# Hyena filters: 64-row low products and a new order in the long convolutions

## The chip, the core and the metric
One core of a Trainium2 chip runs the whole program as one launch. The metric is the device time of one execution in microseconds, lower is better. The core has TensorE (PE: matrix products, with weight loads shown as PEld), VectorE (DVE), ScalarE (ACT), GpSimd (POOL) and SyncE (SP, which issues DMAs). Each engine runs its own instruction list in order; they wait for each other on semaphores.

## The reference
The reference is four transformer-like layers on 512 positions of 1024 channels, in float32: a layer of latent attention, a layer with a Hyena mixer, each followed by a mixture of experts, and two further layers with a retention and convolution mixer and a gated feed-forward part. The change touches the Hyena mixer only:

```python
def bidir_long_conv(u, h_fwd, h_bwd, bias):
    k2 = jnp.concatenate([h_fwd, zeros((1, D)), h_bwd[:0:-1]], axis=0)
    y = irfft(rfft(u, n=2 * L, axis=1) * rfft(k2, axis=0)[None], n=2 * L, axis=1)[:, :L]
    return y + u * bias
...
    hdn = jnp.sin(f3 * (hdn @ w3 + b3))                        # L x 64
    h = (hdn @ w4).reshape(L, HYENA_ORDER, 2, D_MODEL)         # filters, forward and backward
    h = h * decay[:, None, None, :]
    filt = h / (jnp.sum(jnp.abs(h), axis=0, keepdims=True) + EPS)
...
    x1, x2, v = jnp.split(u, 3, axis=-1)
    z = v
    for o, gate in enumerate((x1, x2)):
        z = gate * bidir_long_conv(z, filt[:, o, 0], filt[:, o, 1], filt_bias[o])
    return z @ w_out
```

So each of two orders makes filters from a hidden layer of width 64, normalises them by their summed size, and convolves 1024 channels over 512 positions in both directions; here that is done with a transform written as products with cosine and sine tables.

## The kernel before
The kernel is a list of phases, each with its own block of instructions for every engine and a barrier at its end. Float32 products that must be accurate are done with operands split into a high and a low part (type F32R), each product being a sum of high and low terms.

**`phase_hyena_in`** computes the input projection (12 units `u` of 256 output channels, three F32R products for each tile of 128x128 weights, by `split_matmul`, lines 220 to 222) and, beside it, the hidden layer of the filters and the sizes by which they are divided. The hidden layer stands twice, in partitions 0 to 63 and again in 64 to 127. `hidden_high` is its high part on all 128 partitions. `hidden_low` holds the low part in partitions 0 to 63 (VectorE, line 1822) and zeros in 64 to 127 (ScalarE, line 1769, semaphore `hidden_zero`). The weights `w4` come in pieces, stacked in the same way: high part on top, low part below. One product of the stack with `hidden_high` over 128 rows thus gives two terms at once, and one with `hidden_low` the third. `size_tile` issues this pair 32 times (8 pieces of 4 tiles, lines 1709 and 1710), between the products of units 4 to 11; ScalarE takes absolute values of each tile, VectorE sums them.

**`phase_long_convs`** works through 8 chunks `i` (2 orders, 4 chunks of 256 channels). TensorE's list for a middle chunk is, in this order:

1. the spectrum of z: `transform(Z, which, ...)` for cosine and sine, 32 records (a plain F32 product of 256 columns is shown as two records);
2. `flip_weights(i + 1)`: four transposes of the next chunk's filter weights;
3. `inverse(i - 2)`: the inverse transform of the chunk before the last;
4. `filters(i + 1)`: the next chunk's filters in token-major form, all in F32R; the first tile (j = 0) with four products for each sign, 256 wide (line 1918), the other three tiles with a high and a low product, 512 wide, both signs at once (lines 1922, 1923);
5. the first half of the K transform (spectrum of the filters), `flip_z(i + 1)` (eight transposes of the next z), and the second half of the K transform.

The eight PSUM banks are two halves, `Z` (banks 0 to 3) and `K` (banks 4 to 7); the filters of the next chunk use the Z half once VectorE has read the z spectrum (`u_done`). ScalarE copies half of every spectrum (`odds`), the flipped z (`z_tokens`) and the high part of the flipped weights (`weights_high`). VectorE does the butterflies that finish the spectra, the complex multiplication (`multiply`), the low part of the weights (`weights_low`), the gating of chunk i - 2, the pairs for the inverse, the decay of the next filters (`filter_decay`, line 2050) and the weight sums. Chunk 0 has a piece of its own ahead of the loop: z flip, half the z spectrum, weight flip, the other half, `filters(0, 4)`.

Of the kernel before, what the change touches and what calls it, by code (L numbers as in the profile page):

```python
# [1633 lines left out]
def phase_hyena_in(nc, m, ph, ring, d, following):  # L1634
# [5 lines left out]
    with ExitStack() as ctx:  # L1640
        block, s, stale = ph.open(ctx, *NORM_SEMS, "v", "read_out", "conv", "pads", "here", "tables", "fv",
                                  "layer_sum", "arg", "sine", "decay", "w4_0", "w4_1", "w4_high", "w4_low",
                                  "hidden_high", "hidden_low", "hidden_zero", "tiles", "absed", "normed")
        w1 = on_chip(nc, ctx, "w1", [FILTER_EMB, P], F32)
# [9 lines left out]
        w4_raw, w4_here = (whole, a), (s.w4_0, s.w4_1)  # L1654

        top, bottom = slice(0, FILTER_WIDTH), slice(FILTER_WIDTH, P)

# [31 lines left out]
        @block.tensor  # L1689
        def _(pe):  # L1690
            norm_pe(nc, pe, m, s)
            pe.wait_ge(s.here, 64)
            nc.tensor.matmul(m.psum[:, 6, :], w1[:, :], zT, start=True, stop=True).then_inc(s.layer_sum, 1)
            pe.wait_ge(s.root, 1)
            h_ready = h_tiles(pe, s)

            def size_tile(p, q):

                x, at = 4 * p + q, slice(q * P, q * P + P)
                if x == 0:  # L1700
                    pe.wait_ge(s.arg, 3)
                    pe.wait_ge(s.hidden_low, 1)
                    pe.wait_ge(s.hidden_zero, 1)
                if q == 0:
                    pe.wait_ge(s.w4_low, p + 1)
                if x >= 2:
                    pe.wait_ge(s.absed, x - 1)
                out = m.psum[:, 6 + x % 2, :]
                nc.tensor.matmul(out, stack[:, p % 2, at], m.hidden_high[:, :], start=True, stop=False)
                nc.tensor.matmul(out, stack[:, p % 2, at], m.hidden_low[:, :], start=False, stop=True).then_inc(s.tiles, 1)  # L1710

            for u in range(n):
                if u >= 3:
                    pe.wait_ge(s.read_out, u - 2)
                w = [x.rearrange("p (k m) -> p k m", k=KC) for x in ring.parts(pe, u)]
                for i in range(2 * KC):
                    j, k = (i % 2, i // 2) if u == 0 else (i // KC, i % KC)
                    if u == 0 and j == 0:
                        h_ready(k)
                    mm = split_matmul(nc, m.psum[:, banks(u)[j], :], [x[:, k, j * P:(j + 1) * P] for x in w],  # L1720
                                      [x[:, k, :] for x in m.Hs], k == 0, k == KC - 1)
                    if u >= lag and i % 4 == 1:
                        size_tile(u - lag, i // 4)
                mm.then_inc(ring.used, 1)
                if u < 2:
                    pe.wait_ge(s.sine, u + 1)
                    nc.tensor.matmul(m.psum[:, 6, :], w23[:, u, :], hdn[0:FILTER_WIDTH, :], start=True, stop=True)\
                        .then_inc(s.layer_sum, 1)

        @block.scalar  # L1730
        def _(act):
# [17 lines left out]
            for u in range(n):  # L1749
# [16 lines left out]
                if u == 1:  # L1766
                    act.wait_ge(s.sine, 3)
                    copy(m.hidden_high[:, :], hdn[:, :]).then_inc(s.hidden_high, 1)
                    copy(m.hidden_low[bottom, :], hdn[bottom, :], scale=0.0).then_inc(s.hidden_zero, 1)
                if u == 3:  # L1770
                    act.wait_ge(s.hidden_low, 1)
                    act.wait_ge(s.hidden_zero, 1)
                    first_tiles(m.hidden_high, 0)
                    first_tiles(m.hidden_low, 2)
# [8 lines left out]
        def _(dve):  # L1783
# [14 lines left out]
            ring.make_low_beside(dve)  # L1798
            argument(0)
            for u in range(n):  # L1800
                dve.wait_ge(s.read_out, u + 1)
# [18 lines left out]
                if p == 0:  # L1820
                    dve.wait_ge(s.hidden_high, 1)
                    low_part(nc, m.hidden_low[top, :], hdn[top, :], m.hidden_high[top, :]).then_inc(s.hidden_low, 1)
                if 0 <= p < pieces:
# [16 lines left out]
def phase_long_convs(nc, m, ph, ring, d):  # L1840
# [13 lines left out]
    with ExitStack() as ctx:  # L1854
# [35 lines left out]
        def _(pe):  # L1890
# [10 lines left out]
            def flip_z(i):  # L1901

                if i >= per_order:
                    pe.wait_ge(s.gated, 2 * (i - per_order + 1))
                for j in range(TT):
                    for c in range(2):
# [3 lines left out]

            def filters(i, first):

                w, halves = stacks[i % 2], [stacks[i % 2][:, x * N:x * N + N] for x in range(2)]
                pe.wait_ge(s.w_low, i + 1)
                for sign in range(2):
                    for x, weights in enumerate((halves[sign], halves[1 - sign])):
                        for part in range(2):
                            nc.tensor.matmul(m.psum[:, first, sign * N:sign * N + N], m.first[:, x + 2 * part, :], weights,
                                             start=(x + part == 0), stop=(x + part == 2))
                for j in range(1, TT):  # L1920
                    at, out = slice(j * P, j * P + P), m.psum[:, first + j, :]
                    nc.tensor.matmul(out, m.hidden_high[:, at], w, start=True, stop=False)
                    mm = nc.tensor.matmul(out, m.hidden_low[:, at], w, start=False, stop=True)
                    if j % 2:
                        mm.then_inc(s.raw, 1)

            def transform(out, which, src, done):
# [9 lines left out]
                mm.then_inc(done, 1)  # L1937

            def inverse(i, first):

# [9 lines left out]
            flip_z(0)  # L1950
            pe.wait_ge(s.z_out, 1)
            transform(Z, 0, vt, s.u_sums)
            flip_weights(0)
            transform(Z, 1, vt, s.u_sums)
            filters(0, 4)
            for i in range(chunks):
                if i:
                    pe.wait_ge(s.z_out, i + 1)
                    pe.wait_ge(s.filtered, 2 * i + 2)
                    for which in range(2):  # L1960
                        transform(Z, which, vt, s.u_sums)
                    pe.wait_ge(s.k_done, 2 * i)
# [6 lines left out]
                if i + 1 < chunks:  # L1969
                    pe.wait_ge(s.u_done, 2 * i + 2)  # L1970
                    filters(i + 1, 0)
                if i >= 2:
                    pe.wait_ge(s.gated, 2 * (i - 1))
                transform(K, 0, As[i % 2][:, 0, :, :], s.k_sums)
                if i + 1 < chunks:
                    pe.wait_ge(s.filtered, 2 * (i + 1) + 1)
                    flip_z(i + 1)
                transform(K, 1, As[i % 2][:, 1, :, :], s.k_sums)
# [5 lines left out]
        def _(act):  # L1984
# [16 lines left out]
            z_tokens(0)  # L2001
            odds(0, s.u_sums, Z, s.u_odd, 0)
            weights_high(0)
            odds(0, s.u_sums, Z, s.u_odd, 1)
            for i in range(chunks):
                if i:
                    act.wait_ge(s.k_done, 2 * i)
                    for which in range(2):
                        odds(i, s.u_sums, Z, s.u_odd, which)
                if i + 1 < chunks:  # L2010
                    weights_high(i + 1)
                act.wait_ge(s.u_done, 2 * i + 2)
                odds(i, s.k_sums, K, s.k_odd, 0)
                if i + 1 < chunks:
                    z_tokens(i + 1)
                odds(i, s.k_sums, K, s.k_odd, 1)

        @block.vector
        def _(dve):
# [21 lines left out]

            def filter_decay(i, first):

                dve.wait_ge(decay_here[i % 2], 16 * (i // 2 + 1))
                if i >= 2:
                    dve.wait_ge(s.pairs, 2 * (i - 1))
                for half in range(2):
                    at = slice(2 * half, 2 * half + 2)
                    dve.wait_ge(s.raw, 2 * i + half + 1)
                    tt(As[i % 2][:, :, at, :].rearrange("p s j n -> p j s n"),  # L2050
                       m.psum[:, first + 2 * half:first + 2 * half + 2, :].rearrange("p j (s n) -> p j s n", s=2),
                       decays[i % 2][:, at, :].unsqueeze(2).broadcast_to([P, 2, 2, N]), ALU.mult).then_inc(s.filtered, 1)

# [41 lines left out]
            weight_sums(0)  # L2095
            weights_low(0)
            weight_sums(1)
            for which in range(2):
                butterflies(0, Z, F, which, s.u_odd, s.u_done)
            filter_decay(0, 4)  # L2100
            for i in range(chunks):
# [10 lines left out]
                if i:  # L2112
                    spectrum_pairs(i - 1)
                if i + 1 < chunks:
                    filter_decay(i + 1, 0)
                if i + 2 < chunks:
                    weight_sums(i + 2)
            last = chunks - 1
            for which in range(2):
# [879 lines left out]
```

## Time and profile before

| | |
|---|---|
| median of 3 runs | 3213.65 us (3213.08 to 3218.19) |
| the profiled execution | 3218.19 us, span from first to last instruction 3216.4 us |
| TensorE busy | 2983.1 us, 93% of the span |
| VectorE busy | 2010.5 us, 63% |
| ScalarE busy | 1270.8 us, 40% |
| GpSimd busy | 356.6 us, 11% |
| mean granted TensorE clock | 0.961 of full speed |

Busy time is the union of the instructions' times. Products are pipelined: the duration shown of one is longer than the distance to the start of the next, so costs on TensorE are read from start to start. The granted clock is 1.00 (2.4 GHz) or 0.50 (1.2 GHz); a value between is a mean over a stretch that has both. Times of the trace are counted from the span's start. The phase that ends with the filter sizes runs until about 850 us, the long convolutions from 851 to 1073 us.

### The profile page before, as it was taken

The page shows a single profiled execution, that of the slowest core. Times are in us where ns is not written, and L with a number is a line of the kernel's source. Part 1 is how long each engine was busy: PE and PEld are TensorE (multiplying, and loading weights), DVE is VectorE, ACT ScalarE, POOL GpSimd, SP SyncE. Part 2 cuts the span into 40 slices and gives each one's busy share as a digit, 9 for nine tenths or more (in the row PEclk, how much of TensorE's full clock was granted, in tenths as well). Part 3 has the DMA queues.
Part 4 walks back from the last instruction along what each step waited for, and adds up shares of the span by engine and source line. Part 5 has one row for each costly group of instructions (what it writes and reads, how often), then busy time and mean ns, then how long its engine had stood idle before and what let it go on. Part 6 is the DMA issues. An engine that isn't in the chain of part 4 may idle for free. (4 is left out here: it accounts for less than half of the span.)

```text
span 3216.4 us, 32992 instructions
## 1 busy us (share of the span) xinstructions
PE 2983.1 (93%) x12720; PEld 2342.1 (73%) x12720; DVE 2010.5 (63%) x2440; ACT 1270.8 (40%) x1522; POOL 356.6 (11%) x113
## 2 busy tenths in 40 slices
PE   5897888979899879998999998999989999989998
PEld 5435666758788657777877786888777777778886
DVE  7686699958688359993656644664046665455621
ACT  4442477734311148772222234443132223244422
POOL 0201000000000100000000001444300000024442
PEclk8898899989899989999999998999989999989999
DMA  6144399833200119982222222223222222313222
GB/s 243 59 151 183 123 412 406 320 115 115 69 20 7 32 70 355 352 323 99 92 78 79 92 90 81 92 91 105 105 91 86 79 79 83 114 66 105 91 101 77
DMA packets 91728, 428.39 MB, mean 133 GB/s; under 512 B 10118, under 2 KB 14503, under 8 KB 65224
## 3 DMA queue, kind: packets, MB, share of 16 engines
q1 hardware_dynamic: 88136, 401.36, 34.7%
q10 hardware_dynamic: 3456, 25.17, 2.0%
q8 instruction: 92, 1.51, 0.2%
q14 instruction: 44, 0.36, 0.0%
HBM read 424.39 MB, written 2.10 MB: 133 GB/s over the span
## 5 line engine op out<-in xcount | busy, mean ns | idle before, releaser
L220 PE MATMUL psum<-h_high,weights_low 128*128 128x512 f32 x1856 | 735.7, 396 | 21.3 <-DVE h_low L339 8.7
L221 PE MATMUL psum<-h_high,weights_high 128*128 128x512 f32 x1856 | 729.6, 393 | 0.0
L222 PE MATMUL psum<-h_low,weights_high 128*128 128x512 f32 x1856 | 729.4, 393 | 0.0
L179 ACT ACTIVATE weights_high<-weights_raw 128x2048 fp32r<-128x2048 f32 x166 | 317.8, 1914 | 802.9 <-PE psum L222 769.3
L183 POOL TENSOR_TENSOR weights_low<-weights_raw,weights_high 128x2048 fp32r<-128x2048 f32 x72 | 332.2, 4615 | 2267.8 <-ACT weights_high L179 2267.8
L220 PEld LDWEIGHTS psum<-h_high,weights_low 128*128 128x128 f32 x1856 | 353.0, 190 | 108.3 <-issue 33.1
L339 DVE TENSOR_TENSOR weights_low<-weights_raw,weights_high 128x2048 fp32r<-128x2048 f32 x94 | 215.5, 2293 | 315.7 <-ACT weights_high L179 315.7
L221 PEld LDWEIGHTS psum<-h_high,weights_high 128*128 128x128 f32 x1856 | 353.2, 190 | 75.1 <-issue 1.4
L222 PEld LDWEIGHTS psum<-h_low,weights_high 128*128 128x128 f32 x1856 | 352.4, 190 | 75.1
L1579 DVE TENSOR_TENSOR weights_low<-more_raw,weights_high 128x1024 fp32r<-128x1024 f32 x168 | 203.5, 1225 | 16.8 <-ACT weights_high L1198 10.1
L2739 DVE SCALAR_TENSOR_TENSOR ff_tiles<-psum,params,ff_tiles 128x510 f32<-128x510 f32 (+1 forms) x176 | 123.8, 745 | 135.2 <-ACT ff_tiles L2717 129.3
L1579 DVE TENSOR_TENSOR weights_low<-weights_raw,weights_high 128x1024 fp32r<-128x1024 f32 x168 | 201.8, 1223 | 7.7 <-ACT weights_high L1198 4.1
L1198 ACT ACTIVATE weights_high<-more_raw 128x1024 fp32r<-128x1024 f32 x168 | 178.2, 1061 | 67.3 <-PE psum L1376 36.2
L1374 PE MATMUL psum<-weights_low,slot_x_then_y_high 128*128 128x512 f32 x448 | 184.0, 411 | 13.7 <-DVE weights_low L1579 12.1
L1198 ACT ACTIVATE weights_high<-weights_raw 128x1024 fp32r<-128x1024 f32 x168 | 176.4, 1059 | 37.4 <-PE psum L1376 19.8
L1376 PE MATMUL psum<-weights_high,slot_x_then_y_low 128*128 128x512 f32 x448 | 176.6, 394 | 0.0
L1375 PE MATMUL psum<-weights_high,slot_x_then_y_high 128*128 128x512 f32 x448 | 176.5, 394 | 0.0
L2745 DVE TENSOR_TENSOR ff_tiles<-ff_tiles 128x512 f32<-128x512 f32 x44 | 143.7, 3266 | 30.7 <-ACT ff_tiles L2721 30.7
L2400 DVE SCALAR_TENSOR_TENSOR projections<-long_in,params,projections 128x512 f32<-128x512 f32 x240 | 162.3, 745 | 0.1
L2619 DVE RECIPROCAL token_stats<-token_stats 128x1 f32<-128x1 f32 x16 | 2.6, 163 | 234.3 <-DMA norm_rows<-in_rows 118.4
L220 PE MATMUL psum<-weights_high,ff_low 128*128 128x512 f32 x352 | 139.7, 397 | 7.9 <-POOL weights_low L183 7.9
L221 PE MATMUL psum<-weights_high,ff_high 128*128 128x512 f32 x352 | 139.3, 396 | 0.0
(449 smaller groups left out, 4741.6 us busy)
## 6 DMA issues: line engine op xcount, KB each, us to landing
weights_raw<-in_moe SPq DMA_DIRECT2D x168, 512.0 KB, 5.6
more_raw<-in_moe SPq DMA_DIRECT2D x168, 512.0 KB, 5.6
weights_raw<-in_w_mix SPq DMA_DIRECT2D x76, 1024.0 KB, 4.8
weights_raw<-in_w_ffn SPq DMA_DIRECT2D x66, 1024.0 KB, 4.8
mod_weights<-in_ada_w ACTq DMA_DIRECT2D x24, 1024.0 KB, 8.0
mod_weights<-in_ada_w SPq DMA_DIRECT2D x32, 512.0 KB, 3.7
weights_raw<-in_hy_w_in SPq DMA_DIRECT2D x12, 1024.0 KB, 4.8
mod_weights<-in_ada_w SPq DMA_DIRECT2D x8, 1024.0 KB, 22.8
```

What stands on the lines that cost most here:

```text
L179: self.nc.scalar.activation(self.high[:, g % 2, :], self.raw[:, g % 2, :], ACT.Copy).then_inc(self.high_done, 1)
L183: self.nc.gpsimd.tensor_tensor(self.low[:, g % 2, :], self.raw[:, g % 2, :], self.high[:, g % 2, :].bitcast(F32), ALU.subtract).then_inc(s ...
L220: nc.tensor.matmul(out, w[1], rhs[0], start=start, stop=False)
L221: nc.tensor.matmul(out, w[0], rhs[0], start=False, stop=False)
L222: return nc.tensor.matmul(out, w[0], rhs[1], start=False, stop=stop)
L339: return nc.vector.tensor_tensor(low, value, high.bitcast(F32), ALU.subtract)
L1198: nc.scalar.activation(high[v % 4], raw[v % RAWS], ACT.Copy).then_inc(s.high, 1)
L1374: nc.tensor.matmul(out, xh[:, slot, c, :], wl[:, at], start=(c == 0), stop=False)
L1375: nc.tensor.matmul(out, xh[:, slot, c, :], wh[:, at], start=False, stop=False)
L1376: mm = nc.tensor.matmul(out, xl[:, slot, c, :], wh[:, at], start=False, stop=(c == KC - 1))
L1579: tt(low[v % 4], raw[v % RAWS], high[v % 4].bitcast(F32), ALU.subtract).then_inc(s.low, 1)
L2400: stt(ca[:, j, :], GP[:, j, k:k + S], m.param("cf_w", 1, c_cw + 4 * k + j), ca[:, j, :], ALU.mult, ALU.add).then_inc(s.taps, 1)
```

## The change
The low products (of `hidden_low`, and of the low parts in `m.first`) contract over partitions 0 to 63 only; `hidden_zero` and the copy that wrote zeros fall away, and `hidden_low` gets the low part on all partitions. In the long convolutions the filters of a chunk are made in two halves by sign, each of four tiles of 256 columns, and the second half goes behind the first K transform; `flip_z` moves ahead of the filters. ScalarE's and VectorE's lists follow.

```diff
 (size_tile)
-                    pe.wait_ge(s.hidden_zero, 1)
...
-                nc.tensor.matmul(out, stack[:, p % 2, at], m.hidden_low[:, :], start=False, stop=True).then_inc(s.tiles, 1)
+                nc.tensor.matmul(out, stack[0:FILTER_WIDTH, p % 2, at], m.hidden_low[0:FILTER_WIDTH, :],
+                                 start=False, stop=True).then_inc(s.tiles, 1)
 (ScalarE, VectorE of phase_hyena_in)
-                    copy(m.hidden_low[bottom, :], hdn[bottom, :], scale=0.0).then_inc(s.hidden_zero, 1)
...
-                    low_part(nc, m.hidden_low[top, :], hdn[top, :], m.hidden_high[top, :]).then_inc(s.hidden_low, 1)
+                    low_part(nc, m.hidden_low[:, :], hdn[:, :], m.hidden_high[:, :]).then_inc(s.hidden_low, 1)
 (phase_long_convs, flip_z)
+                if i:
+                    pe.wait_ge(s.u_done, 2 * i)
 (filters)
-            def filters(i, first):
...
+            def filters(i, sign, out):
+
+                w, rest = (stacks[i % 2][:, x * N:x * N + N] for x in (sign, 1 - sign))
+                for j in range(TT):
+                    at = slice(j * P, j * P + P)
+                    if j == 0:
+                        terms = [(m.first[:, 0, :], m.first[0:FILTER_WIDTH, 2, :], w),
+                                 (m.first[:, 1, :], m.first[0:FILTER_WIDTH, 3, :], rest)]
+                    else:
+                        terms = [(m.hidden_high[:, at], m.hidden_low[0:FILTER_WIDTH, at], w)]
+                    for x, (high, low, weights) in enumerate(terms):
+                        nc.tensor.matmul(out[:, j, :], high, weights, start=(x == 0), stop=False)
+                        mm = nc.tensor.matmul(out[:, j, :], low, weights[0:FILTER_WIDTH, :], start=False,
+                                              stop=(x == len(terms) - 1))
+                mm.then_inc(s.raw, 1)
...
+            def z_spectrum(i):
+
+                pe.wait_ge(s.z_out, i + 1)
+                if i:
+                    pe.wait_ge(s.filtered, 2 * i + 2)
+                for which in range(2):
+                    transform(Z, which, vt, s.u_sums)
 (TensorE, ahead of the loop)
-            pe.wait_ge(s.z_out, 1)
-            transform(Z, 0, vt, s.u_sums)
+            z_spectrum(0)
             flip_weights(0)
-            transform(Z, 1, vt, s.u_sums)
-            filters(0, 4)
+            pe.wait_ge(s.w_low, 1)
+            filters(0, 0, K[:, 0:4, :])
+            filters(0, 1, K[:, 4:8, :])
 (TensorE, in the loop, behind the inverse)
-                    pe.wait_ge(s.u_done, 2 * i + 2)
-                    filters(i + 1, 0)
+                    flip_z(i + 1)
+                    pe.wait_ge(s.w_low, i + 2)
+                    filters(i + 1, 0, Z[:, 4:8, :])
...
                 transform(K, 0, As[i % 2][:, 0, :, :], s.k_sums)
                 if i + 1 < chunks:
-                    pe.wait_ge(s.filtered, 2 * (i + 1) + 1)
-                    flip_z(i + 1)
+                    pe.wait_ge(s.z_out, i + 2)
+                    filters(i + 1, 1, Z[:, 0:4, :])
                 transform(K, 1, As[i % 2][:, 1, :, :], s.k_sums)
 (ScalarE)
-            odds(0, s.u_sums, Z, s.u_odd, 0)
-            weights_high(0)
-            odds(0, s.u_sums, Z, s.u_odd, 1)
             for i in range(chunks):
                 if i:
                     act.wait_ge(s.k_done, 2 * i)
-                    for which in range(2):
-                        odds(i, s.u_sums, Z, s.u_odd, which)
+                for which in range(2):
+                    odds(i, s.u_sums, Z, s.u_odd, which)
+                if i == 0:
+                    weights_high(0)
                 if i + 1 < chunks:
                     weights_high(i + 1)
+                    z_tokens(i + 1)
                 act.wait_ge(s.u_done, 2 * i + 2)
-                odds(i, s.k_sums, K, s.k_odd, 0)
-                if i + 1 < chunks:
-                    z_tokens(i + 1)
-                odds(i, s.k_sums, K, s.k_odd, 1)
+                for which in range(2):
+                    odds(i, s.k_sums, K, s.k_odd, which)
 (VectorE)
-            def filter_decay(i, first):
+            def filter_decay(i, sign, of):
...
+                dve.wait_ge(s.raw, 2 * i + sign + 1)
+                tt(As[i % 2][:, sign, :, :], of, decays[i % 2][:, :, :], ALU.mult).then_inc(s.filtered, 1)
...
             weight_sums(0)
-            weights_low(0)
             weight_sums(1)
             for which in range(2):
                 butterflies(0, Z, F, which, s.u_odd, s.u_done)
-            filter_decay(0, 4)
+            weights_low(0)
+            for sign in range(2):
+                filter_decay(0, sign, K[:, 4 * sign:4 * sign + 4, :])
...
-                if i + 1 < chunks:
-                    filter_decay(i + 1, 0)
                 if i + 2 < chunks:
                     weight_sums(i + 2)
+                if i + 1 < chunks:
+                    filter_decay(i + 1, 0, Z[:, 4:8, :])
+                    filter_decay(i + 1, 1, Z[:, 0:4, :])
```

## Rows read from the trace of the kernel before

**Rows 1.** Windows: start:end, length, busy and (instructions) by engine, PE clock, DMA share, GB/s.
```profile
760.00:820.00 60.00, 60.00 (x261) 48.86 (x260) 46.95 (x77) 25.87 (x36) 0.00 (x0) 1.00 0.31 110
...
868.08:870.32 2.24, 0.74 (x4) 0.44 (x5) 0.69 (x1) 0.60 (x1) 0.00 (x0) 0.60 0.38 87
870.32:874.73 4.41, 4.41 (x15) 3.83 (x15) 1.23 (x1) 0.00 (x0) 0.00 (x0) 0.50 0.22 75
...
882.82:895.67 12.85, 7.50 (x37) 6.39 (x35) 11.72 (x14) 2.28 (x4) 0.00 (x0) 0.87 0.01 1
...
907.48:931.87 24.39, 24.39 (x123) 21.52 (x122) 21.66 (x28) 3.90 (x6) 0.00 (x0) 1.00 0.08 22
```
**Rows 2.** Timeline, TensorE in chunk 3: start, length, instruction, records merged.
```profile
931.87 7.07 PE L1934 MATMUL psum<-z_token_major,dft_fwd 128*128 128x256 f32 x32
...
945.93 1.31 PE L1918 MATMUL psum<-weights_high,filter_hidden_first 128*128 128x256 f32 x8
...
947.08 0.40 PE L1922 MATMUL psum<-weights_high,filter_hidden_high 128*128 128x512 f32 x1
...
948.47 3.62 PE L1934 MATMUL psum<-filters_then_y,dft_fwd 128*128 128x256 f32 x16
...
951.93 1.04 PE L1907 MATMUL psum<-consts,x_x_v 128*128 128x128 f32 x8
...
952.80 3.62 PE L1934 MATMUL psum<-filters_then_y,dft_fwd 128*128 128x256 f32 x16
```
**Rows 3.** Timeline, ahead of chunk 0, TensorE and VectorE.
```profile
860.18 3.62 PE L1934 MATMUL psum<-z_token_major,dft_fwd 128*128 128x256 f32 x16
...
861.79 0.43 DVE L2032 TENSOR_TENSOR w_by_channel<-w_by_channel,filter_sizes 128x256 f32<-128x256 f32 x1
...
863.04 0.69 DVE L2059 TENSOR_TENSOR z_spectrum<-psum,odd 128x512 f32<-128x512 f32 x1
...
863.45 1.30 PE L1918 MATMUL psum<-weights_high,filter_hidden_first 128*128 128x256 f32 x8
...
865.67 2.35 DVE L2050 TENSOR_TENSOR filters_then_y<-psum,decay 128x1024 f32<-128x1024 f32 x2
```
**Rows 4.** Timeline, TensorE in the attention: scores (L888, L890), transposes (L898), values (L907).
```profile
171.33 1.02 PE L888 MATMUL psum<-k_nope,q_nope 128*128 128x512 f32 x2
172.28 1.12 PE L890 MATMUL psum<-k_pe,q_pe 64*128 64x512 f32 x2
173.33 0.66 PE L898 MATMUL psum<-consts,probs 128*128 128x128 f32 x4
173.83 1.02 PE L888 MATMUL psum<-k_nope,q_nope 128*128 128x512 f32 x2
...
178.97 3.60 PE L907 MATMUL psum<-probs_t,v_tok 128*128 128x512 f32 x8
```
**Rows 5.** Timeline, TensorE in the first mix phase, around retention scores (L2209).
```profile
1606.33 0.39 PE L222 MATMUL psum<-h_low,weights_high 128*128 128x512 f32 x1
1606.64 2.42 PE L2209 MATMUL psum<-projections 64*128 64x512 f32 x8
1608.99 0.50 PE L220 MATMUL psum<-h_high,weights_low 128*128 128x512 f32 x1
1609.33 0.40 PE L221 MATMUL psum<-h_high,weights_high 128*128 128x512 f32 x1
```
**Rows 6.** Timeline, TensorE at the first size tile.
```profile
742.44 0.39 PE L1709 MATMUL psum<-filter_hidden_high,w_stack 128*128 128x512 f32 x1
742.67 0.40 PE L1710 MATMUL psum<-filter_hidden_low,w_stack 128*128 128x512 f32 x1
```
**Rows 7.** Timeline, TensorE in the first mixture of experts.
```profile
368.28 2.05 PE L1351 MATMUL psum<-shares,weights_low 128*128 128x8 f32 x17
```
**Rows 8.** Windows in the attention and right behind rows 7.
```profile
170.00:175.00 5.00, 5.00 (x17) 1.97 (x17) 3.99 (x11) 1.94 (x4) 0.00 (x0) 1.00 0.33 95
...
370.00:370.50 0.50, 0.50 (x4) 0.50 (x5) 0.13 (x1) 0.00 (x0) 0.00 (x0) 0.67 0.00 0
```

More of the change, by code:

```diff
@@ L1642, in phase_hyena_in @@
                                   "layer_sum", "arg", "sine", "decay", "w4_0", "w4_1", "w4_high", "w4_low",
-                                  "hidden_high", "hidden_low", "hidden_zero", "tiles", "absed", "normed")
+                                  "hidden_high", "hidden_low", "tiles", "absed", "normed")
         w1 = on_chip(nc, ctx, "w1", [FILTER_EMB, P], F32)
@@ L1654, in phase_hyena_in @@
         w4_raw, w4_here = (whole, a), (s.w4_0, s.w4_1)
-        top, bottom = slice(0, FILTER_WIDTH), slice(FILTER_WIDTH, P)
         def banks(u):
@@ L1768, in _ @@
                     copy(m.hidden_high[:, :], hdn[:, :]).then_inc(s.hidden_high, 1)
-                    copy(m.hidden_low[bottom, :], hdn[bottom, :], scale=0.0).then_inc(s.hidden_zero, 1)
                 if u == 3:
                     act.wait_ge(s.hidden_low, 1)
-                    act.wait_ge(s.hidden_zero, 1)
                     first_tiles(m.hidden_high, 0)
@@ L1799, in _ @@
             argument(0)
+            bottom = slice(FILTER_WIDTH, P)
             for u in range(n):
@@ L1909, in flip_z @@
                 mm.then_inc(s.z_flip, 1)
-            def filters(i, first):
[L1913 to L1925, printed above, removed]
+            def filters(i, sign, out):
[12 more added lines that the diff above has]
+                mm.then_inc(s.raw, 1)
             def transform(out, which, src, done):
@@ L1950, in _ @@
             flip_z(0)
-            pe.wait_ge(s.z_out, 1)
-            transform(Z, 0, vt, s.u_sums)
+            z_spectrum(0)
             flip_weights(0)
-            transform(Z, 1, vt, s.u_sums)
-            filters(0, 4)
+            pe.wait_ge(s.w_low, 1)
+            filters(0, 0, K[:, 0:4, :])
+            filters(0, 1, K[:, 4:8, :])
             for i in range(chunks):
                 if i:
-                    pe.wait_ge(s.z_out, i + 1)
-                    pe.wait_ge(s.filtered, 2 * i + 2)
-                    for which in range(2):
-                        transform(Z, which, vt, s.u_sums)
+                    z_spectrum(i)
                     pe.wait_ge(s.k_done, 2 * i)
@@ L2007, in _ @@
                     act.wait_ge(s.k_done, 2 * i)
-                    for which in range(2):
-                        odds(i, s.u_sums, Z, s.u_odd, which)
+                for which in range(2):
+                    odds(i, s.u_sums, Z, s.u_odd, which)
+                if i == 0:
+                    weights_high(0)
                 if i + 1 < chunks:
                     weights_high(i + 1)
+                    z_tokens(i + 1)
                 act.wait_ge(s.u_done, 2 * i + 2)
-                odds(i, s.k_sums, K, s.k_odd, 0)
-                if i + 1 < chunks:
-                    z_tokens(i + 1)
-                odds(i, s.k_sums, K, s.k_odd, 1)
+                for which in range(2):
+                    odds(i, s.k_sums, K, s.k_odd, which)
         @block.vector
@@ L2040, in weights_low @@
                 low_part(nc, stacks[i % 2][bottom, :], m.psum[bottom, 6, :], stacks[i % 2][bottom, :]).then_inc(s.w_low, 1)
-            def filter_decay(i, first):
-                dve.wait_ge(decay_here[i % 2], 16 * (i // 2 + 1))
+            def filter_decay(i, sign, of):
+                if sign == 0:
+                    dve.wait_ge(decay_here[i % 2], 16 * (i // 2 + 1))
                 if i >= 2:
                     dve.wait_ge(s.pairs, 2 * (i - 1))
[L2047 to L2052, printed above, removed]
+                dve.wait_ge(s.raw, 2 * i + sign + 1)
+                tt(As[i % 2][:, sign, :, :], of, decays[i % 2][:, :, :], ALU.mult).then_inc(s.filtered, 1)
             def butterflies(i, of, out, which, ready, done):
```

## The prediction
> **What bounds the kernel now.** The kernel is one long line of TensorE work (93% busy in the table above), so I went to the stretches of time in the two phases that the diff touches, then to the order of instructions inside them. In the filter-size stretch (760 to 820) TensorE is busy for all 60.00 us at clock 1.00, while VectorE has 46.95 and ScalarE 25.87 [rows 1]: whatever a TensorE instruction gains or loses there, the span gains or loses. In the long convolutions a middle chunk takes 24.39 us, TensorE busy for all of it, VectorE for 21.66 [rows 1]. The reader should see in [rows 2] that the chunk is a closed sum of TensorE work: the z spectrum, the weight flip and the inverse 14.06 (931.87 to 945.93), filters 2.54 (to 948.47), first K transform 3.46 (to 951.93), z flip 0.87 (to 952.80), second K transform again 3.46. These add up to 24.39: no wait is left in it. The first two chunks differ: TensorE stands still for parts of them and its clock falls to half [rows 1].
>
> **Part 1: the filters are issued 256 wide.** Before, a chunk's filters are 8 products of 256 columns and 6 of 512. The eight take 1.15 us (945.93 to 947.08), so 0.144 each; the six take 1.39, so 0.23 each [rows 2]. After, each sign has 4 + 3*2 = 10 products, all 256 wide: 20*0.144 = 2.88 us, +0.34 a chunk, if nothing else changes. VectorE's decay stays two instructions of 1024 elements a partition, 1.2 us each (2.35 for both) [rows 3], behind TensorE.
>
> **Part 2: the low products contract over 64 rows.** The removed rows are zeros. The number of columns stays, and so I give the shorter contraction no gain; a bound for one is below. But now every low product of 64 rows stands between products of 128 rows. F32R products over 64 rows are nowhere in this trace, so I take the nearest rows, F32 ones. In the attention, scores alternate 128 rows, 64 rows, then transposes over 128 [rows 4]. Eight 128-row products in a row take 3.60 with the last one's tail of about 0.6, so 0.43 each; two are 0.86. But from L888's start at 171.33 to L890's at 172.28 are 0.95 (0.09 too much), and from 172.28 to the transposes at 173.33 are 1.05 (0.19 too much); the four transposes to 173.83 take 0.50, where the z flip's eight take 0.87 [rows 2], so 0.06 too much. One excursion to 64 rows and back costs 0.09 + 0.19 + 0.06 = 0.35 us. With F32R products on both sides, in the mix phase [rows 5]: from 1606.33 to 1606.64 are 0.31 (0.08 over 0.23), the eight 64-row records take 2.35 where their 2560 columns at 0.43 per 512 are 2.15 (0.20 over), and the next F32R product takes 0.34 (0.11 over): 0.39. The missing time is the array running empty before the first instruction of the other kind, and its weights not being loaded under the product before. I take 0.38 for a 512-wide pair and keep 0.35 and 0.41 as bounds. For 256-wide products part of the weight load shows already (0.144 against half of 0.213 for the columns alone), so a switched product costs between 0.107 + 0.177 = 0.284 and 0.144 + 0.19 = 0.334; I take 0.31, which is 0.332 per pair over the unswitched 0.288.
>
> The Trainium skill, TensorEngine Tiling (Array Packing), section Key Properties, has the rule that changing the tiling mode, as against changing only the tile, drains TensorE; a 64-row contraction is such another mode. [rows 4] agree, with 0.09 us at the change down. By that rule alone, with this 0.09 for each of the 224 changes, the switches would come to 20 us instead of the sum below.
>
> Count of pairs: 32 size tiles (8 pieces of 4) in the input phase, and 10 low products in each of 8 chunks, 80. Both lie on a full TensorE. Input phase: 32*0.38 = 12.2 us (11.2 to 13.1); a pair there now takes two times 0.23 (742.44 to 742.67) [rows 6]. Long convolutions: 80*0.332 = 26.6 us (22 to 30).
>
> **Part 3: the new order.** Three places.
>
> *Before chunk 0.* The weight flip moves behind both z transforms, VectorE's weight sums of chunk 1 wait for that flip, and the butterflies and `weights_low(0)` queue behind them. z starts its second half at 860.18 now [rows 3]; moved ahead of the flip (0.4) it ends near 863.2, the flip at 863.65. VectorE then does the sums (three of 0.42), four butterflies (0.69 each, the first at 863.04 before) and one low part (0.69): 863.9 + 1.2 + 2.7 + 0.7 = 868.5. So filters(0) start near 868.6 and not at 863.45: +5.2. The flip of chunk 1 waits for both decays; it starts at 868.08 now, right behind the decays' end (865.67 + 2.35) [rows 1, 3]. After: 868.6, filters without switches 2.88 at full clock and 4.3 at half (0.213 each), the last decay 1.2 and some 0.2 of signalling: about 873.7, +5.6.
>
> *Chunk 0.* The z flip now goes into the gap in which TensorE waits for chunk 1's weights (2.24 us long, 0.74 of it busy) [rows 1], and the filters that follow took 4.41 us at clock 0.50. After, without switches: 2.24 + 1.8 + 3.46 + 1.44 + 3.46 = 12.4 against 14.74 (868.08 to 882.82), -2.3. *Chunk 1.* The gap of 5.35 us (12.85 less 7.50 busy) ends with VectorE's spectrum work and low part; the z flip may run some 0.8 ahead of that end. Without switches: 13.4 + 1.8 + 3.46 + 1.44 + 3.46 = 23.6 against 24.66, -1.1. Chunks 2 to 6: 5*0.34 = +1.7. Chunk 7 has no filters. Order and width together: 5.6 - 2.3 - 1.1 + 1.7 = **+3.9 us** (0 to +8, as the clock falls).
>
> Does a new wait bite in a middle chunk? `flip_z` waits for `u_done`, which VectorE reaches just ahead of its low part, so some 12 us after the chunk's start (the stretch that the low part ends in chunk 1 is 12.85 long [rows 1]), and TensorE comes there at 14.06; it costs nothing while the inverse (6.7 us) covers it, and as chunks 0 and 1 have no inverse it costs there what is counted above. `z_tokens` moves ahead of ScalarE's K copies: it waits for the flip at 14.93, the K copies for products that end 3 us later. The last decay runs under the second K transform (3.46 against 1.4). VectorE, 21.7 of 24.4 busy, is not made longer, so a longer TensorE chunk only gives it more room. The removed ScalarE copy of zeros (0.63 us, once) and the wider low part of VectorE lie beside a busy TensorE: nothing.
>
> **Sum.** 3.9 + 12.2 + 26.6 = 42.7 us. The profiled execution took 3218.19 us (span 3216.4), which gives 3260.9; it is the slowest of the three runs, 4.5 over their median of 3213.65, so on the median's scale I forecast **3256 us**. Own range of this case: 0 + 11.2 + 22 to 8 + 13.1 + 30, so 3247 to 3265. A measurement of this kernel tells about 0.2%, 6.4 us, from no change.
>
> **Rivals.**
> *A, the other side: F32R products change the contraction at no price.* Then only the order is left, +3.9: **3218 us**, not slower in what can be measured. For it: no row has a 64-row F32R product. Against: in [rows 5] the 128-row product that pays 0.11 on the way back is F32R. It decides below (6.4 - 3.9)/112 = 0.022 us a pair. If moreover the 64-row product hid all its weight load (0.037 at 80 products, 0.019 at 32, 3.6 us), the time would be that of before, 3214.
> *B, only the emptying costs, the weights are loaded ahead:* 224*0.09 = 20, with 3.9 that is **3238 us**. For it: nothing but that the loads of F32R products might be issued earlier; against: the 0.11 and 0.06 on the way back.
> *C, the clock falls in the filters.* In a switched half the columns stream for 1.07 of 3.1 us. At 368.28 a run of products of 8 columns, TensorE busy without a gap, is followed by a clock of 0.67; but in the attention, among the switches, it stays at 1.00 [rows 7, 8]. If it fell: a half of ten products costs 1.4 more (0.45 each), and half of a K transform of 3.46 doubles, 1.7 more; 3.1 over some 12 halves is +37: **3293 us**.
> *D, VectorE becomes the bound:* it would need a chunk under 22 us. The sum goes the other way, so I leave it no chance of its own.
>
> **Chances.** Forecast 0.72, B 0.08, A 0.10, C 0.08, an opposite surprise in the first chunks that makes it faster 0.02. The range leaves out A and C: 3234 to 3276. Faster by over 0.2%: 0.02; within: 0.10; slower: 0.88.
>
> **What would show it.** Right: from one high product to the next in the size tiles some 0.8 us instead of 0.46; a half of the filters some 3.1 us; middle chunks of 27 to 28 us, TensorE still busy from end to end, VectorE unchanged; weight loads of the 64-row products that start with their product and not under the one before; filters(0) 5 us later relative to the start of their phase. Wrong: pitches of 0.144 and 0.23 in those places (A), 0.09 per change (B), or a granted clock under 1.00 in a middle chunk (C). What makes the number wrong most easily is the price of a pair, counted 112 times: 0.05 us more is 5.6 us.

## The result: 1.7% slower, and the profile after

The changed kernel takes 3268.46 us (median of 4 runs, 3266.16 to 3270.36) against 3213.36; the ratio is 1.0169, 95% interval 1.0155 to 1.0182. The forecast was 3256, with a range of 3234 to 3276: slower, by the mechanism that the forecast named, and by 12 us more than it gave. The measured time lies inside the stated range, but over 3 us above the narrower one that the prediction added up from its own terms (3247 to 3265). The profiled execution of after took 3267.18 us (span 3265.4).

Windows of after (start:end, length, busy and count of PE, PEld, DVE, ACT, POOL, PE clock, DMA share, GB/s): a stretch of the input phase, the filters ahead of chunk 0, and chunks 1, 2 and 3. They answer to [rows 1].

```profile
760.00:820.00 60.00, 60.00 (x234) 42.29 (x232) 42.86 (x67) 23.48 (x32) 0.00 (x0) 1.00 0.28 94
...
879.08:890.15 11.07, 9.75 (x21) 5.42 (x21) 2.45 (x2) 0.00 (x0) 0.00 (x0) 0.54 0.00 0
...
906.29:936.46 30.17, 25.61 (x97) 19.74 (x96) 18.87 (x24) 3.90 (x6) 0.00 (x0) 0.83 0.06 17
936.46:966.44 29.98, 29.98 (x129) 24.25 (x128) 21.66 (x28) 3.90 (x6) 0.00 (x0) 0.94 0.06 19
966.44:994.74 28.30, 28.30 (x130) 23.07 (x129) 21.65 (x28) 3.91 (x6) 0.00 (x0) 1.00 0.06 19
```

TensorE is still busy for the whole 60 us of the input phase, but issues 234 products there and not 261: the time is inside the products, and TensorE waits for no other engine. A middle chunk now takes 28.30 us at full clock or 29.98 at 0.94, against 24.39. VectorE's 21.66 us has not moved.

The second size tile of after (the first, at 740.05, has the same distances), TensorE's products and then its weight loads, beside [rows 6]:

```profile
743.45 0.39 PE L222 MATMUL psum<-h_low,weights_high 128*128 128x512 f32 x1
743.68 0.40 PE L1706 MATMUL psum<-filter_hidden_high,w_stack 128*128 128x512 f32 x1
744.00 0.49 PE L1707 MATMUL psum<-filter_hidden_low,w_stack 64*128 64x512 f32 x1
744.43 0.50 PE L220 MATMUL psum<-h_high,weights_low 128*128 128x512 f32 x1
744.76 0.39 PE L221 MATMUL psum<-h_high,weights_high 128*128 128x512 f32 x1
```
```profile
743.46 0.19 PEld L1706 LDWEIGHTS psum<-filter_hidden_high,w_stack 128*128 128x128 f32 x1
744.00 0.18 PEld L1707 LDWEIGHTS psum<-filter_hidden_low,w_stack 64*128 64x128 f32 x1 [0.36 <-issue]
744.42 0.19 PEld L220 LDWEIGHTS psum<-h_high,weights_low 128*128 128x128 f32 x1 [0.24 <-issue]
744.53 0.19 PEld L221 LDWEIGHTS psum<-h_high,weights_high 128*128 128x128 f32 x1
```

Read from start to start: 0.32, 0.43 and 0.33 us where 0.23 each stood, so 1.08 for 0.69 to 0.70, **0.385 us for one excursion to 64 rows and back** (one or more 64-row products between products of 128 rows). The load rows say what it consists of. The load of L1706 starts at 743.46, under the product before. Those of L1707 and of the following L220 start with their own product (744.00, 744.42), each behind an idle stretch of the loader: at a change of contraction nothing is loaded ahead.

A half of the filters in chunk 2 at full clock, then the K transform behind it, and in a fence of their own two products ahead of chunk 0, at half clock:

```profile
951.80 0.38 PE L1923 MATMUL psum<-weights_high,filter_hidden_first 64*128 64x256 f32 x1
952.11 0.38 PE L1922 MATMUL psum<-weights_high,filter_hidden_first 128*128 128x256 f32 x1
952.42 0.38 PE L1923 MATMUL psum<-weights_high,filter_hidden_first 64*128 64x256 f32 x1
...
954.61 5.41 PE L1934 MATMUL psum<-filters_then_y,dft_fwd 128*128 128x256 f32 x16
959.67 0.47 PE L1922 MATMUL psum<-weights_high,filter_hidden_first 128*128 128x256 f32 x1
```
```profile
884.17 0.58 PE L1923 MATMUL psum<-weights_high,filter_hidden_first 64*128 64x256 f32 x1
884.68 0.58 PE L1922 MATMUL psum<-weights_high,filter_hidden_first 128*128 128x256 f32 x1
```

From start to start every filter product has 0.31 us, and 0.51 at half clock. The K transform that took 3.46 us [rows 2] takes 5.06 here (954.61 to 959.67), because the clock falls some 0.4 us after it has begun:

```profile
954.00:955.00 1.00, 1.00 (x5) 0.72 (x5) 1.00 (x3) 0.00 (x0) 0.00 (x0) 0.98 0.00 0
955.00:956.00 1.00, 1.00 (x4) 0.82 (x3) 0.97 (x3) 0.00 (x0) 0.00 (x0) 0.50 0.00 0
```

Where the time is, by stretches of the two profiled executions (from start to start of the instructions that open them), beside the terms of the forecast:

| stretch | before | after | difference | forecast |
|---|---|---|---|---|
| input phase (L307 to first z flip) | 172.43 | 185.20 | +12.8 | +12.2 |
| z flip to weight flip of chunk 1 | 16.95 | 28.65 | +11.7 | +5.6 + 3.3 |
| chunk 0 | 14.74 | 16.14 | +1.4 | -2.3 + 3.3 |
| chunk 1 | 24.66 | 30.17 | +5.5 | -1.1 + 3.3 |
| chunks 2 to 6 | 121.94 | 146.53 | +24.6 | +1.7 + 16.6 |
| chunk 7 to the next phase's products | 45.47 | 45.81 | +0.3 | 0 |
| sum | | | +56.3 | +42.7 |

The rest of the program, whose instructions are the same, was 7.3 us shorter in this execution than in the profiled one of before; that one was 4.5 us above its median. So the spans differ by 49.0 and the medians by 55.1.

### The profile page after: what moved, and what is told of

It is laid out like the page before. It is cut to its first block and busy times, and to the rows that moved or that the text cites. A ratio compares the mean times of both kernels' runs of the same rounds, so it can differ in the third digit from the quotient of the medians.

```text
span 3265.4 us, 33084 instructions
## 1 busy us (share of the span) xinstructions
PE 3034.0 (93%) x12768; PEld 2357.7 (72%) x12768; DVE 2008.9 (62%) x2440; ACT 1270.0 (39%) x1521; POOL 356.6 (11%) x113
## 5 line engine op out<-in xcount | busy, mean ns | idle before, releaser
L220 PE MATMUL psum<-h_high,weights_low 128*128 128x512 f32 x1856 | 738.2, 398 | 21.3 <-DVE h_low L339 8.7
L220 PEld LDWEIGHTS psum<-h_high,weights_low 128*128 128x128 f32 x1856 | 352.3, 190 | 113.2 <-issue 39.4
L1374 PE MATMUL psum<-weights_low,slot_x_then_y_high 128*128 128x512 f32 x448 | 184.6, 412 | 13.1 <-DVE weights_low L1579 12.4
L220 PE MATMUL psum<-weights_high,ff_low 128*128 128x512 f32 x352 | 139.2, 395 | 7.9 <-POOL weights_low L183 7.9
```

The costliest lines, as they stand in the source:

```text
L220: nc.tensor.matmul(out, w[1], rhs[0], start=start, stop=False)
L1374: nc.tensor.matmul(out, xh[:, slot, c, :], wl[:, at], start=(c == 0), stop=False)
```

## The experiments

Ratios are to the kernel before, measured beside each variant. The contraction is told as rows: 128, with zeros in the lower half of the low operand, or 64.

**rows128: the new order with 128 rows.**

```diff
-                        terms = [(m.hidden_high[:, at], m.hidden_low[0:FILTER_WIDTH, at], w)]
+                        terms = [(m.hidden_high[:, at], m.hidden_low[:, at], w)]
...
-                        mm = nc.tensor.matmul(out[:, j, :], low, weights[0:FILTER_WIDTH, :], start=False,
+                        mm = nc.tensor.matmul(out[:, j, :], low, weights[:, :], start=False,
```
(and so in `m.first` and in `size_tile`; `hidden_zero` is back)

> The changed kernel, but all low products contract over 128 rows again (the zeros in partitions 64 to 127 are back); order and 256-wide filters stay. Theory (the switches between 64 and 128 rows are the cost, with the clock they pull down): only the new order is left, 3214 + 4 = 3217 us, between 3212 and 3222; middle chunks of 24.39 + 0.34 = 24.7 us at clock 1.00. Rival 1 (the new order and the narrow products are the cost): over 3240 us, middle chunks still 27 us or more. Rival 2 (each has half of it): near 3240.

Measured: 3218.9 us, ratio 1.0011 (1.0002 to 1.0020). A middle chunk, and two neighbouring filter products in it:

```profile
957.79:982.20 24.41, 24.41 (x130) 21.83 (x128) 21.65 (x28) 3.91 (x6) 0.00 (x0) 1.00 0.07 23
```
```profile
948.79 0.28 PE L1924 MATMUL psum<-weights_high,filter_hidden_high 128*128 128x256 f32 x1
948.90 0.28 PE L1925 MATMUL psum<-weights_high,filter_hidden_low 128*128 128x256 f32 x1
```

So the new order with its narrow filters costs 3.5 us by the ratio (0.6 to 6.4), and 64 rows some 50. A 256-wide product takes 0.12 us here and not the 0.144 that the prediction read from the eight of [rows 2]. Those eight stand 0.12 apart too; this is the second to the eighth of them, in the kernel before:

```profile
946.24 1.00 PE L1918 MATMUL psum<-weights_high,filter_hidden_first 128*128 128x256 f32 x7
```

From 946.24 to 947.08 seven products take 0.84 us. Only the first has 0.31, because the trace shows its start 0.03 us behind that of the last record of the inverse. So the narrow filters cost a middle chunk nothing (24.41 for 24.39). Against the changed kernel's 28.30 that leaves 3.89 us for 10 excursions, 0.389 each: the same price as with 512 columns.

**rows64_old_order: the kernel before with 64 rows.**

```diff
-                    mm = nc.tensor.matmul(out, m.hidden_low[:, at], w, start=False, stop=True)
+                    mm = nc.tensor.matmul(out, m.hidden_low[0:FILTER_WIDTH, at], w[0:FILTER_WIDTH, :], start=False, stop=True)
```
(and so in the first tile and in `size_tile`)

> The kernel before, but its low products contract over 64 rows; order and widths stay as before. 32 pairs in the input phase at 0.385 us as now measured there are 12.3; 7 low products in each of 8 chunks are 56 pairs at 0.33 to 0.38, 19 to 21 us. Theory: 3214 + 32 = 3246 us, and up to 10 more where the clock falls behind the one long switched stretch of a chunk: 3246 to 3256. Rival 1 (order is the cost): under 3225 us.

Measured: 3266.96 us, ratio 1.0168 (1.0154 to 1.0182); 11 us over my own upper value. Two middle chunks, and the K transform behind the switched filters of the first of them:

```profile
933.85:964.15 30.30, 30.30 (x124) 23.92 (x122) 21.83 (x28) 3.90 (x6) 0.00 (x0) 0.89 0.06 18
...
992.82:1019.92 27.10, 27.10 (x124) 21.96 (x123) 21.74 (x28) 3.90 (x6) 0.00 (x0) 1.00 0.07 20
```
```profile
953.80 6.18 PE L1936 MATMUL psum<-filters_then_y,dft_fwd 128*128 128x256 f32 x16
```

The chunk at full clock costs 2.71 over 24.39, which is 7 times 0.387. The other four of the five middle chunks take 28.67 to 30.30, up to 3.2 us more for the clock: here the switched products are one run of over 5 us (947.92 to 953.80), and the transform behind it takes 6.02 us (to 959.82) instead of 3.46. The five lose 11.0 us to the clock; those of the changed kernel, which splits the run by a K transform, lose 5.1. So the new order does give something back, but only to a kernel that has 64 rows: with 24 excursions more it has the same total.

**in64only: 64 rows in the input phase alone.** The changed kernel with `conv` products as in rows128 and `size_tile` as in the change.

> The changed kernel with 64 rows only in the 32 size tiles of the input phase; the long convolutions contract over 128 rows. Theory: the kernel with 128 rows everywhere plus 12.3 us (32 pairs at 0.385), so 3229 if that one is at 3217. Rival 1: no difference to it that can be told.

Measured: 3229.85 us, ratio 1.0052 (1.0039 to 1.0066), 11 us over rows128. In the traces the input phase takes 185.15 us against 173.28 of rows128 and 172.43 of before.

**conv64only: 64 rows in the long convolutions alone.** The changed kernel with `size_tile` as before.

> The changed kernel with 128 rows in the input phase, 64 rows in the long convolutions only. Theory: 12.3 us under the changed kernel plus or minus 4 for where the half-clock stretches fall, 3252 to 3260 us, ratio 1.013. Most of the filters ahead of chunk 0 at 0.51 us a product (half clock), middle chunks 28.3 or 30.0 us. Rival (the two places are not additive, and a total this size comes from the clock alone): over 3264 us.

Measured: 3259.90 us, ratio 1.0155 (1.0141 to 1.0169); the input phase is back at 172.43 us. Over rows128's 1.0011 that is 1.4%, 46 us, for the 80 excursions of the long convolutions: 31 at 0.385, and the rest I put down to the clock. The expected ratio of 1.013 is missed, but the changed kernel, measured again beside this one (after_again, below), has 1.0185: 11.4 us more, where 12.3 were expected.

**grouped: the same 64-row products with fewer changes between them.**

```diff
+                for tiles in ((0, 2), (1, 3)):
+                    group = [t for t in terms if t[0] in tiles]
+                    for x, (j, high, low, weights) in enumerate(group):
+                        nc.tensor.matmul(out[:, j, :], high, weights, start=(x == 0 or group[x - 1][0] != j), stop=False)
+                    for x, (j, high, low, weights) in enumerate(group):
+                        mm = nc.tensor.matmul(out[:, j, :], low, weights[0:FILTER_WIDTH, :], start=False,
+                                              stop=(x == len(group) - 1 or group[x + 1][0] != j))
```

> The changed kernel, all low products over 64 rows as in it, the same products of the same shapes, but within a half of the filters three high ones are followed by their three low ones, then two and two: 4 changes of contraction in a half instead of 10, 32 pairs in the long convolutions instead of 80. Theory (the change of contraction costs, not the 64 rows): 48 pairs at 0.332 are 16 us less, 3252 us, and up to 12 less again where the clock now holds, so 3240 to 3252; a low product behind a low one costs 0.144 us, middle chunks some 26 us. Rival 3 (a 64-row product itself is slow, whatever its neighbours): within 5 us of 3268.

Measured: 3246.80 us, ratio 1.0101 (1.0086 to 1.0117). A middle chunk, and the first group of 64-row products in its filters with the products around it:

```profile
956.08:982.02 25.94, 25.94 (x129) 22.30 (x128) 21.65 (x28) 3.90 (x6) 0.00 (x0) 1.00 0.07 21
```
```profile
971.44 0.28 PE L1922 MATMUL psum<-weights_high,filter_hidden_high 128*128 128x256 f32 x1
971.65 0.38 PE L1924 MATMUL psum<-weights_high,filter_hidden_first 64*128 64x256 f32 x1
...
971.87 0.28 PE L1924 MATMUL psum<-weights_high,filter_hidden_first 64*128 64x256 f32 x1
971.99 0.27 PE L1924 MATMUL psum<-weights_high,filter_hidden_low 64*128 64x256 f32 x1
972.19 0.39 PE L1922 MATMUL psum<-weights_high,filter_hidden_high 128*128 128x256 f32 x1
...
972.42 0.28 PE L1922 MATMUL psum<-weights_high,filter_hidden_high 128*128 128x256 f32 x1
```

Three 64-row products in a row take 0.54 us (971.65 to 972.19); in alternation three take 0.93. The distances split the price, against a base of 0.12: 0.21 from the last high product to the first of 64 rows (0.09 over), then 0.22 (0.10 over), 0.12 (nothing), 0.20 to the product of 128 rows (0.08 over), and 0.23 behind it (0.11 over). That is 0.38 to 0.39 in all, two changes at 0.08 to 0.09 and two late loads at 0.10 to 0.11; the 64-row product in the middle costs just what one of 128 rows costs. The chunk is 1.53 over rows128's for 4 excursions, 0.38 each, and all five middle chunks are at clock 1.00. Rival 3, that a 64-row product is slow by itself, is refuted.

**size_pairs and in_pairs128: the same at the size tiles.** Two tiles are issued together, their high products first, 16 excursions instead of 32; once on the changed kernel, once on in64only.

```diff
-                    if u >= lag and i % 4 == 1:
-                        size_tile(u - lag, i // 4)
+                    if u >= lag and i % 8 == 1:
+                        size_pair(u - lag, i // 4)
```

> The changed kernel with its 64-row products; in the input phase two size tiles are issued together, their two high products ahead of their two low ones: 16 excursions to 64 rows there instead of 32. Theory (each excursion costs 0.385 us): 6.2 us less than the changed kernel, ratio to before 1.015, about 3262 us. Rival 3 (the 64-row product itself costs): no difference, 1.017.

> 64 rows only in the input phase, where the size tiles are issued in twos (16 excursions instead of 32); the long convolutions contract over 128 rows. Theory (0.385 us an excursion; what the run with paired tiles did not show in its total was eaten by half-clock filters behind it, which 128 rows do not have): 6.2 us under the kernel with 64 rows in the input phase alone, ratio to before 1.0033, 3222 to 3225 us. Rival 3 (paired tiles save nothing): 1.005, 3230 us.

Measured: size_pairs 3268.51 us, ratio 1.0167 (1.0154 to 1.0181), no gain at all; in_pairs128 3224.81, ratio 1.0044 (1.0030 to 1.0058), against 1.0052 without pairs: less by 2.6 us by the ratios, with overlapping intervals. The totals did not bring the 6.2 us. The input phases did: 179.28 us against 185.20, and 178.45 against 185.15. In size_pairs half of the gain or more is spent again in the long convolutions, the larger part ahead of chunk 1; where the rest of in_pairs128's went is not shown, as its profiled execution (3220.91) is the fastest of its five:

```profile
888.04 0.58 PE L1925 MATMUL psum<-weights_high,filter_hidden_first 128*128 128x256 f32 x1
...
892.63 0.58 PE L1926 MATMUL psum<-weights_high,filter_hidden_low 64*128 64x256 f32 x1
893.14 6.26 PE L1937 MATMUL psum<-filters_then_y,dft_fwd 128*128 128x256 f32 x16
899.04 0.47 PE L1925 MATMUL psum<-weights_high,filter_hidden_first 128*128 128x256 f32 x1
```

Its switched filters of chunk 1 run at half clock to the last (0.51 us each), where after came back to full clock at the third product, and the transform behind them takes 5.9 us. From the first z spectrum to the second are 45.75 us, 4.0 more than in after. That conv64only has the same 45.78, without pairs, shows that the pairs are not what does it; and the changed kernel itself has 43.31 in its second profile (after_again), so a part of the 4.0 is the difference between one execution and another. From the first z flip to the products of the next phase it is 272.2 us in size_pairs, as in conv64only, against 267.3 and 269.4 in the two profiles of the changed kernel: 2.8 to 4.9 of the 5.9 us gained are gone.

**prologue: rows128 with the start of the kernel before.**

```diff
-            z_spectrum(0)
-            flip_weights(0)
+            pe.wait_ge(s.z_out, 1)
+            transform(Z, 0, vt, s.u_sums)
+            flip_weights(0)
+            transform(Z, 1, vt, s.u_sums)
             pe.wait_ge(s.w_low, 1)
```
(ScalarE's and VectorE's lists ahead of the loop as before, too)

> 128 rows everywhere, the new order in the loop, but ahead of chunk 0 the order of the kernel before (weight flip between the two halves of the z spectrum, low part of the weights ahead of the second weight sums). Theory (the new prologue costs 5 to 6 us and the new place of the z flip gives some back in chunks 0 and 1): 5 us under the kernel with 128 rows in the same call's terms, ratio to before about 0.9995, 3209 to 3214 us; filters(0) start some 12 us after the phase's first transposes instead of 17.5. Rival (the prologue is hidden by what follows): no difference to it, ratio 1.001.

Measured: 3211.91 us, ratio 0.9994 (0.9985 to 1.0003). Its second z spectrum starts 4.3 us earlier than in rows128 (26.23 us behind the first, 30.52 there). filters(0) come 12.4 us behind the phase's first flip, as expected, and run at full clock (0.12 us a product), where 15 of the 20 of rows128 run at half clock (0.21). The first product of prologue, with the shown start of a first product as above:

```profile
859.90 0.47 PE L1924 MATMUL psum<-weights_high,filter_hidden_first 128*128 128x256 f32 x1
```

It is the best version of the study, and not to be told from the kernel before.

**after_again: the changed kernel a second time.**

> The changed kernel once more, in the call with the two others: 3268 us, ratio 1.017. It serves to see whether the stretches of half clock fall on the same chunks in another execution. Theory (a switched half lets the clock fall or not by where it stands in time): other chunks of 30.0 us, the same two lengths. Rival (the same instruction always triggers it): the same three chunks, 2, 4 and 6.

Measured: 3271.25 us, ratio 1.0185 (1.0171 to 1.0199). Three of its z spectra, the marks from which the chunks are counted:

```profile
939.31 7.07 PE L1934 MATMUL psum<-z_token_major,dft_fwd 128*128 128x256 f32 x32
967.60 7.07 PE L1934 MATMUL psum<-z_token_major,dft_fwd 128*128 128x256 f32 x32
997.58 7.07 PE L1934 MATMUL psum<-z_token_major,dft_fwd 128*128 128x256 f32 x32
```

Chunk 2 takes 28.29 here and chunk 3 takes 29.98; in the first profile it was the other way round, and so on in alternation (29.98, 28.30, 29.98, 28.29, 29.98 there; 28.29, 29.98, 28.29, 29.98, 28.29 here). The same two lengths on the other chunks: it is not the instruction alone that makes the clock fall.

## Why the prediction was right, and where it was short

**That 64 rows among 128 cost, and what.** Right. F32 rows of the attention and the mix phase gave 0.35 and 0.39 [rows 4, 5]; F32R products pay 0.385. For the input phase 12.2 were forecast and 12.8 measured. The 1.08 us of the size tile split into 0.09 over at the change down (L1706 to L1707), 0.20 at the 64-row product and 0.10 at the product behind it. The 0.20 is both the late load of that product and the change back, as the rows of grouped show, where the two stand apart (0.10 and 0.08). So about 0.09 at each of the 224 changes is 20 of the 43 us of the 112 excursions, and the rest is loads that no longer run ahead, about 0.10 behind each change. The Trainium skill, TensorEngine Tiling (Array Packing), section Key Properties, has the rule that changing the tiling mode drains TensorE. The trace agrees with it at the change itself, where 0.09 us are lost, and charges as much again for the loads.

**The price of a pair at 256 columns.** Sized at 0.332 over a base of 0.288, it is 0.387 over a base of 0.24. The switched product itself was sized rightly, 0.31 us; the base was not, since 1.15 us divided by 8 takes in the early shown start of the first product. The two errors nearly cancel: 3.66 a chunk forecast with the +0.34 for the width, 3.89 measured at full clock (28.30 less 24.41). The number comes out this near partly by luck, as the width costs nothing and the excursion costs more.

**The clock, the step that failed.** The forecast's own case let the clock hold in the filters of the middle chunks and gave rival C 0.08, with +37. The signs that it named for itself were middle chunks of 27 to 28 us, and a clock under 1.00 in a middle chunk as a sign of being wrong; the chunks are 28.3 and 29.98 us, and 0.94 is there in three of five. The measured case lies between: three of five middle chunks pay 1.69 each (5.1 in sum), chunk 1 pays some 3 (its first ten filter products run at half clock, and the first part of the K transform behind them), and the filters ahead of chunk 0 stay at half clock through nearly all of 9.7 us, where I had allowed for half clock only at the price of unswitched filters. Of the 13.6 us that the sum is short, 12.4 lie in these three rows of the table (2.8, 3.3, 6.3), and of the 6.3 only 1.2 are not clock. What the engine did before the falls is shown by contrast: ten products with nine changes between them (a fall in two or three of the five middle chunks, in each of four profiles), one unsplit run of 14 (falls in four of five chunks, and longer), the same ten products with three changes (no fall), ten products over 128 rows (no fall). Rival C was right that the clock can fall in the switched filters and wrong in how often, since I let it happen in some 12 halves or in none. What decides between one chunk and the next, whose instructions are the same, stays open.

**The order.** Forecast +3.9, measured 0.11%, 3.5 us (0.6 to 6.4), and +4.2 in the long convolutions of the traces. Its parts are less well hit: from the first z spectrum to the second +1.9 (+3.3 forecast), chunk 1 no difference (-1.1 forecast), chunks 2 to 6 +0.3 (+1.7 forecast), and +2.0 in the tail from chunk 7 on, whose instructions are the same, with a stretch of half clock in it. That +2.0 is not the order's doing: the changed kernel has 45.81 and 47.51 us there in its two profiles. So that the sum of the order came out is in part luck. The piece ahead of chunk 0 was placed right: filters(0) start 17.58 us behind the first z flip, 17.5 by the forecast, and VectorE's weight sums stand behind the flip as described:

```profile
874.05 0.60 PE L1895 MATMUL psum<-consts,root 128*128 128x128 f32 x4
879.08 0.38 PE L1922 MATMUL psum<-weights_high,filter_hidden_first 128*128 128x256 f32 x1 [4.43 <-DVE weights_high L339]
```
```profile
874.69 0.43 DVE L2036 TENSOR_TENSOR w_by_channel<-w_by_channel,filter_sizes 128x256 f32<-128x256 f32 x1 [7.83 <-PE psum L1895]
```

**New waits in a middle chunk.** None, as forecast: TensorE is busy for 29.98 of 29.98. **Rivals A and B** fall: A by rows128 and in64only, B by the 0.33 us, and not 0.23, of the product behind an excursion (at 744.43).

Open: whether 0.385 would shrink if both contractions were of 64 rows in different halves of the array; no run had that.

## What to carry to other kernels

A contraction that is cut to the rows that hold data saved nothing on TensorE here: a 64-row product among its like takes the same 0.12 us as one of 128 rows. It costs 0.385 us at each excursion from 128 rows and back, where zeros in the other rows cost TensorE nothing. If short contractions are needed, put them together: products of one kind in a row pay once. And a small saving read in one phase has to be checked in the next: here half or more of the 6 us gained in the input phase was gone again by the end of the long convolutions, at least in part to a longer stretch of half clock.

## What the runs showed of the hardware

A run of products can have TensorE shown as busy without a gap and still end in half clock: [rows 7, 8] have it for products of 8 columns, after has it for 256 columns that take 0.31 us, where 0.12 are enough at 128 rows. At half clock a switched product takes 0.51 us, where an unswitched one takes 0.21. Ahead of chunk 0 (879.08 to 888.76) the clock of after fell at the third of 20 switched products and did not come back in the other 17. It came back during the second of the next ten switched products, behind the weight flip and the z flip; in size_pairs those ten ran at half clock too, and it came back only in the plain transform behind them.
